# Query weight panels staged in dead memory during the dense stage, with split PSUM banks

### What does this kernel compute?

```python
def peer_ffn(x, w_pq, sub_keys, peer_u, peer_v):
    q = jnp.einsum('bsd,dhk->bshk', x, w_pq).reshape(B, S, PEER_HEADS, 2, PEER_HALF)   # 8 heads, 2 x 128
    sc = jnp.einsum('bshpk,hpnk->bshpn', q, sub_keys)
    s_top, i_top = lax.top_k(sc, 16)
    cand = (s_top[..., 0, :, None] + s_top[..., 1, None, :]).reshape(B, S, 8, 256)
    cand_idx = (i_top[..., 0, :, None] * 128 + i_top[..., 1, None, :]).reshape(B, S, 8, 256)
    f_s, f_pos = lax.top_k(cand, 16)
    e_idx = jnp.take_along_axis(cand_idx, f_pos, axis=-1)
    gates = jax.nn.softmax(f_s, axis=-1)
    ub, vb = peer_u[e_idx], peer_v[e_idx]          # 128 experts per token, rows of 1024
    a = gelu(einsum('td,ted->te', x, ub))
    return einsum('te,ted->td', a * gates, vb)

for l in range(2):
    x = x + mixers(rmsnorm(x)) ; x = x + cross_attention(rmsnorm(x), mem) ; x = x + peer_ffn(rmsnorm(x), ...)
```

### What does the change do?

Panels 25 and 26 get places of their own in the arena: the columns of the gates (`G0`) and of `z` (`Z0`), whose contents of the dense stage are dead by then. Panel 25 is asked for once the output panels are being split, panel 26 once the unit `co3` of the cross-attention is multiplied; panels 27 and 28 go into the two ordinary slots as soon as the last dense panels there are split. The tile slots are put in another order, so that those over the staged panels are tiles 4 to 7 of the first step, and in each layer the gathers for tiles 4 and 6 of even steps wait until panel 25 or 26 is split. Queries of even and odd heads use two PSUM banks, and their scores use the two banks `tp` instead of one bank of `mm`. The pieces of heads 4 to 7 stand after tiles 3, 5, 9 and 11 instead of 1, 5, 9 and 11, and ScalarE prepares them two tiles ahead.

```diff
-LATE_PANEL = PQ_PANEL + 2
-PIECE_AFTER = (1, 5, 9, 11)
+PIECE_AFTER = (3, 5, 9, 11)
...
-        tiles = [cols(2048 * i, 2048) for i in (0, 1, 2, 3, 4, 6, 7, 8)]
+        tiles = [cols(2048 * i, 2048) for i in (2, 6, 7, 8, 3, 4, 0, 1)]
+        staged = {PQ_PANEL: cols(G0, PANEL), PQ_PANEL + 1: cols(Z0, PANEL)}
...
+        def panel(k):
+            return staged[k] if k in staged else panels[:, k % PSLOTS, :]
+        def panel_sem(k):
+            return staged_in[k - PQ_PANEL] if k in staged else panel_in[k % PSLOTS]
         def wait_panel(e, l, k):
-            e.wait_ge(panel_in[k % PSLOTS], (l * len(range(k % PSLOTS, LATE_PANEL, PSLOTS)) + k // PSLOTS + 1) * 16)
+            same = [m for m in range(PANELS) if panel_sem(m) is panel_sem(k)]
+            e.wait_ge(panel_sem(k), (l * len(same) + same.index(k) + 1) * 16)
...
 SyncE, for k in range(PANELS):
+                    if k == PQ_PANEL + 1:
+                        wait_proj_done(e, l, "co3")
+                    if k in staged:
+                        if k > PQ_PANEL:
+                            e.dma_start(panel(k), stream[l * PANELS + k]).then_inc(panel_sem(k), 16)
+                        continue
                     if k >= 2:
-                        e.wait_ge(w_lo_ready, l * SPLITS + PIECES * (k - 1))
+                        e.wait_ge(w_lo_ready, l * SPLITS + PIECES * (k - 1 if k < PQ_PANEL else k - 3))
...
-                    if k > LATE_PANEL:
-                        e.wait_ge(late_panel_in, l * 32 + 16)
-                    if k >= LATE_PANEL:
-                        e.dma_start(panels[:, k % PSLOTS, :], stream[l * PANELS + k]).then_inc(late_panel_in, 16)
-                        continue
-                    e.dma_start(panels[:, k % PSLOTS, :], stream[l * PANELS + k]).then_inc(panel_in[k % PSLOTS], 16)
+                    e.dma_start(panel(k), stream[l * PANELS + k]).then_inc(panel_sem(k), 16)
+                    if k == V_PANEL - 1:
+                        e.wait_ge(w_lo_ready, l * SPLITS + PIECES * OUT_PANEL + 1)
+                        e.dma_start(panel(PQ_PANEL), stream[l * PANELS + PQ_PANEL]).then_inc(panel_sem(PQ_PANEL), 16)
...
 TensorE:
-                def query_piece(h, quarter):
+                def query_piece(h, quarter, parity):
-                    if quarter == 0 and not (isinstance(h, int) and l * HEADS + h == 0):
-                        e.wait_ge(query_out, l * HEADS + h)
+                    if quarter == 0 and not (isinstance(h, int) and l * HEADS + h < 2):
+                        e.wait_ge(query_out, l * HEADS + h - 1)
-                            o = mm[0][:, j * T:(j + 1) * T]
+                            o = mm[parity][:, j * T:(j + 1) * T]
...
-                def head_scores(h):
+                def head_scores(h, parity):
-                        e.wait_ge(score_out, (l * HEADS + h) * NB)
+                        e.wait_ge(score_out, (l * HEADS + h - 1) * NB)
-                            ins = e.matmul(mm[1][:, o:o + NK], ...
+                            ins = e.matmul(tp[parity][:, o:o + NK], ...
...
 VectorE:
-                query_rests(l, 7, 12)
+                query_rests(l, 7, 10)
                 e.wait_ge(rstd_ready, l * ROOTS + 6)
                 ffn_rows(0)
-                query_rests(l, 12, STRAIGHT)
+                query_rests(l, 10, STRAIGHT)
...
 ScalarE:
                 query_highs(l, 7, 10)
                 gate_exps(l, 0, 0)
-                queries_out(1)
                 query_highs(l, 10, 11)
-                scores_out(1)
-                query_highs(l, 11, 14)
-                queries_out(2)
-                query_highs(l, 14, 15)
-                scores_out(2)
+                queries_out(1, 1)
+                query_highs(l, 11, 12)
+                scores_out(1, 1)
+                query_highs(l, 12, 15)
+                queries_out(2, 0)
                 query_highs(l, 15, STRAIGHT)
-                queries_out(3)
-                scores_out(3)
+                scores_out(2, 0)
+                queries_out(3, 1)
+                scores_out(3, 1)
+                wait_panel(e, l, PQ_PANEL + 2)
+                wait_panel(e, l, PQ_PANEL + 3)
...
                 with e.Fori(0, 2) as hh:
-                    e.wait_ge(late_panel_in, (l * 2 + hh + 1) * 16)
...
-                            if j in PIECE_AFTER:
-                                quarter = PIECE_AFTER.index(j)
+                            expert_weight(i, s, j)
+                            if j + 2 in PIECE_AFTER:
+                                quarter = PIECE_AFTER.index(j + 2)
                                 query_high(l, i + 4, quarter, half_head(rows, quarter, s))
-                            expert_weight(i, s, j)
...
 GpSimd:
                             e.wait_ge(tile_used, (l * STEPS + i) * TOPK + j + 1)
+                            if s == 0 and j in (4, 6):
+                                e.wait_ge(w_lo_ready, l * SPLITS + PIECES * (PQ_PANEL + j // 2 - 1))
                             e.nop(nofuse=True)
                             e.indirect_dma_start(tiles[j % SLOTS], None, experts, ...
```

More of the change, by code:

```diff
@@ L242, in trunk @@
         panel_in = [sem(f"panel_in{i}") for i in range(PSLOTS)]
-        late_panel_in = sem("late_panel_in")
+        staged_in = [sem(f"staged_in{i}") for i in range(2)]
         query_done = sem("query_done")
@@ L695, in query_piece @@
                         ins.then_inc(query_done, 1)
-                def head_scores(h):
+                def head_scores(h, parity):
                     e.wait_ge(query_out, l * HEADS + h + 1)
-                    if not (isinstance(h, int) and l * HEADS + h == 0):
-                        e.wait_ge(score_out, (l * HEADS + h) * NB)
+                    if not (isinstance(h, int) and l * HEADS + h < 2):
+                        e.wait_ge(score_out, (l * HEADS + h - 1) * NB)
                     e.nop(nofuse=True)
@@ L705, in head_scores @@
                             o = (2 * b + p) * NK
-                            ins = e.matmul(mm[1][:, o:o + NK], queries[:, p * T + b * P:p * T + (b + 1) * P],
+                            ins = e.matmul(tp[parity][:, o:o + NK], queries[:, p * T + b * P:p * T + (b + 1) * P],
                                            keys[:, ds((2 * h + p) * NK, NK)], start=True, stop=True)
@@ L726, in _ @@
                     for quarter in range(QUARTERS):
-                        query_piece(h, quarter)
+                        query_piece(h, quarter, h % 2)
                         if quarter == 0 and h > 1:
-                            head_scores(h - 1)
+                            head_scores(h - 1, (h - 1) % 2)
                     if h == 0:
                         e.wait_ge(keys_in_s, l * 16 + 16)
-                        head_scores(0)
+                        head_scores(0, 0)
                 open_sums(0)
                 open_sums(1)
-                head_scores(3)
+                head_scores(3, 1)
                 with e.Fori(0, 2) as hh:
@@ L742, in _ @@
                             if j in PIECE_AFTER:
-                                query_piece(i + 4, PIECE_AFTER.index(j))
+                                query_piece(i + 4, PIECE_AFTER.index(j), s)
                             if j == 13:
-                                head_scores(i + 4)
+                                head_scores(i + 4, s)
                 with e.Fori(0, 2) as hh:
@@ L792, in query_rests @@
                     h, quarter = t // QUARTERS, t % QUARTERS
-                    query_rest(l, h, quarter, half_head(panels[:, (PQ_PANEL + h // 2) % PSLOTS, :], quarter, h % 2))
+                    query_rest(l, h, quarter, half_head(panel(PQ_PANEL + h // 2), quarter, h % 2))
             def turn_rest(l, unit):
@@ L1357, in query_highs @@
                         wait_panel(e, l, PQ_PANEL + t // PIECES)
-                    query_high(l, h, quarter, half_head(panels[:, (PQ_PANEL + h // 2) % PSLOTS, :], quarter, h % 2))
+                    query_high(l, h, quarter, half_head(panel(PQ_PANEL + h // 2), quarter, h % 2))
             def turn_high(l, unit):
@@ L1571, in _, with queries_out, scores_out @@
                 query_highs(l, 4, 7)
-                def queries_out(h):
+                def queries_out(h, parity):
                     e.wait_ge(query_done, l * HEADS + h + 1)
-                    e.activation(queries, mm[0][:, :], ACT.Copy).then_inc(query_out, 1)
-                def scores_out(h):
+                    e.activation(queries, mm[parity][:, :], ACT.Copy).then_inc(query_out, 1)
+                def scores_out(h, parity):
                     e.wait_ge(score_done, l * HEADS + h + 1)
@@ L1582, in scores_out @@
                     for b in range(NB):
-                        e.activation(scores[:, ds(b * HEADS + h, 1), :], mm[1][:, b * T:(b + 1) * T].unsqueeze(1),
+                        e.activation(scores[:, ds(b * HEADS + h, 1), :], tp[parity][:, b * T:(b + 1) * T].unsqueeze(1),
```

(28 more changed lines are left out.)

### What does the profiler show before the change?

The page is one execution under the profiler, slowest core; times in us unless marked ns, Lnnn a source line. Parts: engine busy times, 40 slices in busy tenths (PEclk is TensorE's granted clock), DMA queues, the critical chain, the costliest instruction groups (busy, mean ns, idle before and its releaser), DMA issues.

```text
span 2052.1 us, 24298 instructions
## 1 busy us (share of the span) xinstructions
PE 1757.9 (86%) x6336; PEld 1037.0 (51%) x6336; DVE 1406.2 (69%) x3147; ACT 990.9 (48%) x2497; POOL 653.4 (32%) x529
## 2 busy tenths in 40 slices
PE   8999998899878777877799999988998877787876
PEld 6787987554323222222287879875443322232222
DVE  5578656677866776676665785466787677667766
ACT  5565554355444444444455655545545444444443
POOL 0000000354444555555300000003444554455452
PEclk9999999899999999999999999999999999999999
DMA  7444442999999999999954445429999999999996
GB/s 281 164 185 164 164 168 99 362 421 422 422 421 422 421 421 422 422 422 422 407 192 152 166 154 189 160 111 421 419 422 421 421 422 422 421 421 422 422 422 264
DMA packets 85116, 670.95 MB, mean 327 GB/s; under 512 B 9904, under 2 KB 10032, under 8 KB 11312
## 3 DMA queue, kind: packets, MB, share of 16 engines
q0 software_dynamic: 73728, 536.90, 63.0%
q1 hardware_dynamic: 11168, 132.12, 16.9%
q10 hardware_dynamic: 144, 0.98, 0.1%
HBM read 668.92 MB, written 1.05 MB: 326 GB/s over the span
## 4 chain that ended last, share of the span: by engine, by line
PE 43%; DMA 21%; DVE 12%; issue 8%; ACT 7%; POOL 6%; DVEq 2%; ACTq 1%; POOLq 0%; SPq 0%
DMA arena<-experts,expert 21%; PE mm L446 7%; PE mm L449 7%; PE mm L450 7%; PE pair L720 6%; POOL arena L1659 6%; DVE arena L1258 6%; PE mm L720 4%; PE mm L475 1%; PE mm L474 1%; PE mm L470 1%; ACT L1607 1%; ACT L1395 1%; PE mm L687 1%; PE mm L691 1%
## 5 line engine op out<-in xcount | busy, mean ns | idle before, releaser
L1659 POOL DMA_INDIRECT arena<-experts,expert x512 | 639.7, 1249 | 673.5 <-PE pair L720 315.3
L1258 DVE CUSTOM_DVE_ANT_0 arena<-xn,arena 128x1024 f32<-128x1024 f32 x512 | 627.5, 1226 | 312.9 <-DMA arena<-experts,expert 273.3
L720 PE MATMUL mm<-arena 128*128 128x512 f32 x1024 | 503.8, 627 | 137.3 <-ACT arena L1612 137.3
L720 PE MATMUL pair<-arena 128*128 128x512 f32 x1024 | 492.2, 619 | 98.2 <-ACT arena L1612 98.1
L720 PEld LDWEIGHTS mm<-arena 128*128 128x128 f32 x1024 | 182.7, 194 | 458.5 <-ACT arena L1612 309.0
L1607 ACT ACTIVATE gelu<-dots 128x1 f32<-128x1 f32 x512 | 103.0, 201 | 607.5 <-DVE dots L1258 606.9
L779 DVE TENSOR_TENSOR w_lo<-panels,w_hi 128x512 fp32r<-128x512 f32 x400 | 269.7, 690 | 169.5 <-ACT w_hi L1343 168.2
L720 PEld LDWEIGHTS pair<-arena 128*128 128x128 f32 x1024 | 184.2, 193 | 376.7 <-ACT arena L1612 215.5
L1343 ACT ACTIVATE w_hi<-panels 128x512 fp32r<-128x512 f32 x400 | 250.2, 632 | 242.2 <-PE mm L446 198.6
L1644 POOL TENSOR_TENSOR rstd<-var,half 128x2 f32<-128x2 f32 (+2 forms) x13 | 13.6, 1043 | 717.4 <-DVE var L771 436.1
L1612 ACT ACTIVATE arena<-consts,weight 128x128 f32<-128x128 f32 x512 | 205.5, 401 | 35.5 <-issue 0.4
(11 more groups left out here) (190 smaller groups left out, 1905.4 us busy)
## 6 DMA issues: line engine op xcount, KB each, us to landing
panels<-stream SPq DMA_DIRECT2D x56, 2048.0 KB, 7.6
arena<-experts,expert POOLq DMA_INDIRECT x512, 14.1
panels<-stream SPq DMA_DIRECT2D x4, 1024.0 KB, 8.6
params<-params_in SPq DMA_DIRECT2D x2, 1728.0 KB, 18.3
arena<-mem_in SPq DMA_DIRECT2D x2, 1024.0 KB, 10.6
arena<-keys_in SPq DMA_DIRECT2D x2, 1024.0 KB, 9.6
x<-x_in SPq DMA_DIRECT2D x1, 1024.0 KB, 5.1
out<-xn SPq DMA_DIRECT2D x2, 512.0 KB, 3.2
```

Source lines behind the costliest of these rows:

```text
L720: ins = e.matmul(sums[b][:, h * BW:(h + 1) * BW], diag[:, j % SLOTS, :], tiles[j % SLOTS][:, D + h * BW:D + (h + 1) * BW], start=False, st ...
L1258: e.tensor_tensor_reduce(u, xn[:, b, :], u, 1.0, 0.0, ALU.mult, ALU.add, dots[:, s, j:j + 1]) \
L1659: e.indirect_dma_start(tiles[j % SLOTS], None, experts, bass.IndirectOffsetOnAxis(expert[:, s, j:j + 1], 0)) \
```

### How fast was the old version?

| | |
|---|---|
| median of 3 runs | 2050.5 us |
| profiled execution, its own time | 2053.86 us |
| its span | 2052.1 us |
| PE busy | 1757.9 us (86%) |
| VectorE (DVE) busy | 1406.2 us (69%) |
| ScalarE (ACT) busy | 990.9 us (48%) |
| gather queue (q0) | 536.90 MB, 63.0% of 16 engines' span |
| stream queue (q1) | 132.12 MB, 16.9% |
| panel loads | 56 of 2048 KB and 4 of 1024 KB |
| expert gathers | 512, 14.1 us from issue to landing (median) |

### Did it help?

About level: a run takes 0.36% less time than it did.

The changed kernel takes 2041.8 us (median of 6 runs, 2038.9 to 2043.8) against 2050.8 us for the kernel before in the same comparison: a ratio of 0.9964 with a 95% interval of 0.9949 to 0.9978. In a second comparison, made with the experiments, it took 2041.4 us against 2048.1 us, ratio 0.9972 (0.9957 to 0.9988). A single execution of either kernel scatters by several us (2041.4 to 2053.8 us in 35 executions of the kernel before), and the median of the unchanged kernel before lay anywhere from 2045.0 to 2050.8 us in four comparisons.

A forecast was written before the change was run, and what follows sets the result against it. DMA engines bound the expert stages, with the ninth gather's start setting each end; 4.5 us saved in each of two layers gave 2050.5 - 9 = 2041.5 us, range 2034 to 2048.

The forecast's parts named there:

- The stage is bound by transfers, each at its full price: Start of each layer's expert stage: DMA engines bound it at 422 GB/s; each 2 MB panel costs 4.97 us.
- removing transfers at the start gives little by itself: Expert stage start: of 10 us transfer removed per layer not all comes back; engines run dry at about 384 us.
- The obvious reading: Expert stages: transfer taken out of the bound stage is won one to one, 20 us in all; no chance given.
- The ninth gather's time sets the end, one to one: Expert stage: its end is the ninth gather's start plus 248 times 2.49 us.
- The split banks bring the ninth gather some 2 us forward: Chain of straight query pieces: 0.6 us copy and about 0.15 us handover leave it two or three times, some 2 us.
- What the gather no longer queues behind, and the dip that goes: Expert stage start: no queueing behind a panel, about 2.5 us in the second layer; lost rate worth some 2 us mostly returns.
- The dip to 384 and 362 GB/s: Expert stage start: slower DMA worth some 2 us mostly goes, as the third dot no longer waits for a query piece.
- Holding gathers seven and eight back costs nothing: Expert stage start: the staged panel is used up near 378 us, when six gathers are just through, so no cost.
- The path to a slower kernel: Expert stage start: held gathers delay first dots and ninth gather some 13 us a layer, giving 2056 us; slower: chance 0.06.
- The place of the first query piece of heads 4 to 7: Expert stage start: the third dot no longer waits for a query piece, so a dip worth some 2 us mostly goes.

### Why was the prediction right, and where one term was too large?

The main cause first. Each expert stage is bound by the DMA engines, but its start is not: eight gathers of 1 MB fit the eight tile slots, take 20 us, and the ninth can only go out when TensorE has used the first tile, 26 to 29 us after the first gather. In the kernel before two panel loads of 5 us each filled just that time. With all four query panels loaded in the dense stage, 9.9 us of transfer left the stage per layer, and 5.9 us and 5.7 us of it came back as time in which the engines lacked work (301, 332 and 383 GB/s, then 219 and 385, where the steady stage moves 422). What remains, about 4 us per layer by this count, is the gain: the two stages went from 1327.5 to 1320.4 us (means of two profiles each), 3.6 us per layer, and the whole from 2050.8 to 2041.8 us and, in a second comparison, from 2048.1 to 2041.4 us. It is that large only because the shorter path to the first tiles (split banks, and the first late query piece two tiles later) keeps the hole short: with the two loads left out and nothing else changed the hole took 8.9 of the 9.9 us, and only 1.4 us over both stages were won.

- **The stage is bound by transfers, each at its full price.** Right for the middle of the stage: four more loads of 2 MB, put into the changed kernel where the engines had long been busy, made the stages 20.1 us longer behind the ninth gather, 5.0 us each (4.8 us each by the later of two marks for the end of the first stage); 4.97 us had been foreseen.
- **But removing transfers at the start gives little by itself.** Right, and stronger than foreseen: with the two late loads left out of the kernel before and nothing else changed, its time stayed the same (ratio 1.0012, 0.9997 to 1.0027), its stages shrank by 1.4 us, and the engines fell to 104 GB/s for 10 us. The obvious reading, 20 us for 20 us of transfer, was wrong by nearly all of it.
- **The ninth gather's time sets the end, one to one.** Right in the changed kernel: 3.4 us more of TensorE work per layer ahead of it made the two stages 6.9 us longer, and nothing was caught up by the gathers behind. But it is not the whole of it. Of two kernels with the banks of before and no panel loads in the expert stage, with equal ninth gathers (55.2 and 54.9 us after the first, both layers in sum), the one with the new place of the query pieces had stages 3.9 us shorter. The prediction counted 248 gathers at full rate behind the ninth, but right behind it the rate is not yet full: 30 to 40 us after the first gather the engines moved 341 and 350 GB/s in the one (first and second layer), 388 and 406 GB/s in the other.
- **The split banks bring the ninth gather some 2 us forward.** Right: with the panels staged and the banks of before it came 27.2 and 27.7 us after the first, with the split banks 25.8 and 25.9 (26.1 and 25.9 in a second profile). Two waits of TensorE for a copy, 0.78 us each, went out of this path. By themselves, in the kernel before, the banks gave only 0.9 us over both stages: the gather came as early but queued behind the panels, and the stages behind it were 3.5 us longer. With the panels out of the stage and the pieces in their old place they were worth 4.5 us (5.9 against 1.4 us under the kernel before).
- **What the gather no longer queues behind, and the dip that goes, were priced at 2.5 us per layer.** This is the term that was too large: behind the ninth gather the stages shrank by 1.1 us in the first layer and 1.8 us in the second, 3.0 us in sum where 5 had been counted. The dip to 384 and 362 GB/s that was counted as lost in the first layer stood in that one profile; in a second profile of the same kernel the same windows held 419 and 424 GB/s, so there was mostly nothing to win back. And the changed kernel has a dip of its own there, 383 and 385 GB/s behind its hole.
- **Holding gathers seven and eight back costs nothing.** Right: without staged panels and without the hold the seventh went out 4 us sooner, and the stages took 653.1 and 668.5 us, as with the hold (652.2 and 667.6 us, and 653.0 and 667.9 us). The path to a slower kernel was that they would delay the ninth by 13 us; they did not delay it at all.
- **The place of the first query piece of heads 4 to 7** (after tile 3 instead of tile 1) was said to be part of the dip. Putting it back in the changed kernel cost 1.4 us over both stages, little more than two profiles of one kernel differ by. Yet with the banks of before it went with 3.9 us (panels out of the stage and banks of before: 5.3 us under the kernel before with the new place, 1.4 us with the old one). So with the panels gone, the new place alone brings 3.9 us, the split banks alone 4.5 us, and both together 5.8 us: they shorten the same hole, and the prediction, which gave the banks 2 us per layer and the place a part of the dip, had no such overlap in its sum. The new place alone, on the kernel before with its panel loads, was not tried.

The predicted 2041.5 us and the measured 2041.8 us agree better than the reasons do: 9 us were summed and the stages gave 7.2 us (6.8 us with other marks for their ends). The whole gave 9.0 us in the first comparison and 6.7 us in the second, so that the number was met to 0.3 us is luck.

On the chain to the ninth gather there is also a table load of ScalarE for the gelu, 1.28 us, right ahead of the first weight. The Trainium skill, "ScalarE: Activation LUTs", section "What ACT_TABLE_LOAD costs", gives about 1283 ns for it; the trace agrees, in both layers:

```profile
377.72 1.28 ACT L1621 ACT_TABLE_LOAD   x1
```

No kernel here moved it. As the end followed the ninth gather one to one when TensorE's work ahead of it was made longer, it should be part of the price of each layer; that was not tried.

### What carries over to other kernels?

When a stage is bound by DMA but starts with a fixed number of buffers, its end is roughly the time at which the first buffers are given back plus the remaining transfers. Ahead of that point the engines have spare time, and a transfer placed there is nearly free (two loads of 5 us left out per layer gave 1.4 us over both stages), while the same transfer later costs its full length (5.0 us a load). So moving loads out of the start of such a stage pays by as much as the path to the first freed buffers is shortened too, and the two should be changed and measured together. Here loads left out alone gave 1.4 us over both stages and split banks alone 0.9 us; loads moved out gave 5.3 us with a later place for the query pieces, 5.9 us with the split banks, and 7.2 us with both. It is not the first freed buffer alone that counts, but the ones right behind it as well. Where executions scatter by more than the effect, compare the length of the stage that was changed in two profiles of each kernel, not the whole, and try a second mark for each end of the stage.

### What did the runs show that was not expected?

The ninth gather depends on the TensorE clock after a short idle. In the profiles of all kernels TensorE idles for 3.35 us while ScalarE evicts the last scores, loads its table and makes the first diagonal. Windows of 2 us of the kernel after (PEclk is the third number from the end):

```profile
378.00:380.00 2.00, 0.00 (x0) 0.00 (x0) 0.21 (x1) 1.84 (x5) 0.00 (x0) 0.69 1.00 418
380.00:382.00 2.00, 1.89 (x3) 0.86 (x4) 0.14 (x1) 1.79 (x7) 0.00 (x0) 0.50 0.95 389
382.00:384.00 2.00, 2.00 (x4) 0.97 (x3) 1.87 (x4) 1.77 (x7) 0.00 (x0) 0.50 0.14 57
384.00:386.00 2.00, 2.00 (x4) 0.73 (x4) 1.76 (x8) 0.85 (x3) 0.94 (x1) 0.60 0.00 0
386.00:388.00 2.00, 2.00 (x6) 0.88 (x5) 1.93 (x8) 0.90 (x3) 0.71 (x1) 1.00 0.85 258
```

and of the changed kernel with two more loads of 2 MB in each expert stage, around the same idle (these loads come 140 us later):

```profile
380.00:382.00 2.00, 0.00 (x0) 0.00 (x0) 0.91 (x7) 1.90 (x5) 0.00 (x0) 1.00 1.00 422
382.00:384.00 2.00, 1.19 (x3) 0.68 (x4) 0.00 (x0) 1.79 (x6) 0.00 (x0) 1.00 1.03 426
384.00:386.00 2.00, 2.00 (x6) 0.84 (x5) 1.30 (x2) 1.73 (x7) 0.43 (x1) 1.00 0.52 217
386.00:388.00 2.00, 2.00 (x6) 0.87 (x5) 1.93 (x9) 1.53 (x5) 1.70 (x2) 1.00 0.01 4
```

In the first the granted clock fell to 0.50 (1.2 GHz) during the idle and stayed there until about 385 us: the first 16 matmuls of the expert tiles took 9.84 us (380.11 us on). In the second it stayed at 1.00 (2.4 GHz) and the same 16 took 7.13 us (382.81 us on). From the first of them to the ninth gather 4.56 us passed in the one and 2.76 us in the other, so the ninth gather came 2 us earlier, 23.9 us after the first. The work of TensorE ahead of the idle is the same in both. The clock stayed at 1.00 in both layers of this one profile; in the other ten it was 0.50 to 0.62 between the first of these matmuls and the ninth gather. What decides it is not shown here. The Trainium skill, "TensorE: Matmul & The Clock Gate", part 1 ("The HAM clock gate"), says that the gate goes by how busy TensorE has been lately and that the same kernel differs from run to run in it; the fall during the idle agrees with the first, and these two traces, alike up to there, with the second.

Scatter of the granted clock sits in the dense stages too. Windows of the first dense stage, kernel before, and then kernel after; this part of the program does the same work in both:

```profile
83.00:160.00 77.00, 77.00 (x378) 63.87 (x379) 53.03 (x103) 45.50 (x98) 0.70 (x1) 0.98 0.40 151
160.00:235.00 75.00, 72.21 (x356) 60.28 (x356) 59.39 (x99) 40.49 (x71) 2.33 (x2) 0.98 0.45 169
```

```profile
83.00:160.00 77.00, 77.00 (x383) 63.81 (x381) 54.50 (x103) 47.43 (x101) 0.47 (x1) 1.00 0.41 153
160.00:235.00 75.00, 72.21 (x378) 61.08 (x377) 60.26 (x101) 40.22 (x71) 2.84 (x3) 1.00 0.45 169
```

A granted clock of 0.98 over 77 us against 1.00 is 1.5 us of work, twice that in both windows together; the first gather came 3.6 us earlier in that profile of the changed kernel (358.85 instead of 362.48 us), and in its second profile by 0.3 us only (362.17 us). A gain read from this one pair of spans (2052.1 and 2040.2 us, a difference of 11.9 us) would have credited the change with some 3 us that are not its own.
